# Hybrid attention, SSD and PEER block on one Trainium2 core: expert rows summed in 64x64 tiles, one ring for both tables, and a plan by VectorE load

## The chip, the cores and the metric

The kernel runs as one program on one core of one Trainium2 chip. The metric is the device time of one execution in microseconds (us), lower is better. One more execution of each kernel is recorded by the hardware profiler; its "span" is the time from the first to the last recorded instruction. Engines are named as in the profile: PE is TensorE, PEld its weight loads, DVE is VectorE, ACT is ScalarE, POOL is GpSimd, SP is SyncE.

## The reference, cut to what matters

One decoder layer over 1024 tokens of width 1024, all float32. The part that the change is about is the last one, a PEER mixer with a table of 16,384 rows `u` and as many rows `v`. For each token, 8 heads choose 16 experts each, so 128 slots a token:

```python
u_sel = jnp.take(u, eidx, axis=0)                                  # 128 rows of 1024 per token
act = jax.nn.gelu(jnp.einsum('thkd,td->thk', u_sel, xb), approximate=False) * g
v_sel = jnp.take(v, eidx, axis=0)
return jnp.einsum('thk,thkd->td', act, v_sel)
```

Ahead of it, per block of 128 tokens: a causal convolution and an SSD chunk; a sparse attention in which an index score picks the top 256 keys, then softmax attention over up to 1024 keys; an output projection, two RMS norms; and the choice of experts (16 lists of 128 scores, top 16 of each, then top 16 of 256 sums for each of 8 heads).

## The kernel before, in words

There are 8 token blocks of 128 tokens (one token a partition). A first part (projections of all blocks, spilled to DRAM) and the mixing of block 0 come first. From then on two things are woven together: `experts(b)`, the PEER sum of block b, and `mixing(b+1)`, all that has to be done for the next block before its experts are known.

`experts(b)` goes through 128 slots twice. A **u row** is one indirect DMA by POOL (L609, 128 rows of 4 KB, 512 KB in all, into one of six buffers), then one multiply and reduce by DVE (L1414) into a column of `dots`. When a head's 16 dots are there, ACT takes the gelu (L797) and DVE multiplies by the gates (L1402, "weights"). A **v row** is an indirect DMA (L625, one of four buffers of its own), a scaled identity by ACT (`diag`, L806, 128x128, four of them in turn), and on PE the product diag.T @ row added into two PSUM banks (`VB`), two calls of 512 columns (L1047). A float32 call is two LDWEIGHTS and two MATMUL instructions. After 128 slots ACT sums the squares (L784), takes a root (L713), DVE scales and adds (L1382 to L1385) and SP stores.

The order on each engine is written out by hand: `plan(PHASES)` makes a list of steps, each "u", "v" or "w" (a v row left over from the block before), with a stage number; `Weave.upto(stage)` lets the mixing generator of the engine go on to that stage between the steps. In mixing, stages 0 to 28 are convolution and SSD, 30 to 38 index scores, 39 to 115 the choice of 256 keys (32 rounds of MAX8 and MATCH_REPLACE8 on DVE, L1261 and L1264), 116 to 143 attention, 144 to 162 projections, 162 to 207 the choice of experts (DVE). Each of the six middle blocks has the same plan; 75 of the 128 v rows of a block are left to the next. POOL issues gathers in the order of the plan and waits for its buffer to come free; DVE waits for its row to land. Mixing uses PSUM banks 2 to 7, as `SB`, `TB`, `OB` and `XB`.

In attention each head has scores on PE (L979), a scale and mask by DVE (L1278), a row maximum by DVE (L1282), exp by ACT (L748), transposes, a copy by ACT (L755), and the product with the values (L985).

Of the kernel before, what the change touches and what calls it, by code (L numbers as in the profile page):

```python
# [6 lines left out]
ALU = mybir.AluOpType  # L7
# [7 lines left out]
P = 128  # L15
D = 1024
# [29 lines left out]
UR = 6  # L46
VR = 4
GR = 4
SHORT = TOPK // P
V_USED = SLOTS + 1  # L50
END = 1 << 30

# [6 lines left out]

PHASES = ((-1, 6, 4, 0), (28, 7, 16, 0), (38, 9, 4, 0), (116, 8, 51, 0), (117, 8, 0, 0), (144, 40, 0, 8),
          (148, 11, 0, 2), (149, 4, 0, 1), (151, 2, 0, 1), (152, 2, 0, 1), (155, 2, 0, 1), (156, 2, 0, 1),
          (159.6, 8, 0, 2), (160, 1, 0, 1), (162, 4, 0, 1), (206, 14, 0, 29), (207, 0, 0, 5))
FIRST_PHASES = ((-1, 30, 0, 0), (28, 14, 0, 12), (116, 2, 0, 0), (144, 28, 0, 6),
                (148, 12, 0, 2), (149, 4, 0, 1), (156, 8, 0, 4), (159.6, 8, 0, 2), (160, 1, 0, 1), (162, 4, 0, 1),
                (206, 17, 0, 22), (207, 0, 0, 2))
LAST_PHASES = ((0, 17, 75, 0), (0, 8, 0, 0), (0, 103, 0, 93), (0, 0, 0, 35))
LEFT = sum(w for _, _, w, _ in PHASES)  # L70


def plan(phases):


    steps, done, stage = [], [0, 0, 0], -2.0
    for end, *counts in phases:
        base, total = list(done), sum(counts)
        for i in range(total):
            k = max(range(3), key=lambda k: (base[k] - done[k] + counts[k] * (i + 1) / total, -k))  # L80
            slot = done[k] + (SLOTS - LEFT if k == 1 else 0)
            done[k] += 1
            steps.append(("uwv"[k], slot, stage + (end - stage) * (i + 1) / total))
        stage = float(end)
    assert done[0] == SLOTS and done[1] in (0, LEFT) and done[2] in (SLOTS, SLOTS - LEFT)
    return steps


def moments(steps):


    at = {}
    u_steps = [i for i, step in enumerate(steps) if step[0] == "u"]
    for h in range(HEADS):

        n = h * PK + PK - 1 + UR
        i = u_steps[n] if n < SLOTS else min(u_steps[-1] + 4, len(steps) - 1)
        at.setdefault(i, []).append(("gelu", h))
        at.setdefault(i + 2, []).append(("weights", h))
    for i, (kind, slot, _) in enumerate(steps):  # L100
        if kind == "v" and slot % PK == 0:
            assert any(("weights", slot // PK) in at.get(j, ()) for j in range(i + 1)), slot
    first_v = next(i for i, step in enumerate(steps) if step[0] == "v")
    last_w = max([i for i, step in enumerate(steps) if step[0] == "w"] + [first_v - 9])
    at.setdefault(last_w + 1, []).append(("sum", 0))
    at.setdefault(last_w + 5, []).append(("finish", 0))
    at.setdefault(last_w + 14, []).append(("commit", 0))
    return at


class Signal:

# [7 lines left out]
    def at(self, b, k):  # L120
        return b * self.per + (k - self.first * self.per)

    def wait(self, eng, b, k):

        value = self.at(b, k)
        if not (isinstance(value, int) and value == 0):
            eng.wait_ge(self.sem, value)
# [43 lines left out]
def uses(ring, r):  # L171

    return len(range(r, SLOTS, ring))


def hybrid_block(nc, x, c, positions, w_ada, b_ada, pre_mix_g, post_mix_g, w_in, conv_w, conv_b, dt_bias,
# [3 lines left out]
    with ctx:  # L180
# [25 lines left out]
        causal = sb("causal", SEQ + 7 * P, BF16)  # L206
# [25 lines left out]
        ring = sb("ring", (UR + VR) * D)  # L232
        u_ring = [ring[:, i * D:(i + 1) * D] for i in range(UR)]
        v_ring = [ring[:, (UR + i) * D:(UR + i + 1) * D] for i in range(VR)]
        diag = [sb(f"diag{i}", P) for i in range(GR)]
# [7 lines left out]
        dtwi = sb("dtwi", NB * 16)  # L243
# [8 lines left out]
        negmax = sb("negmax", HEADS)  # L252
        psums = sb("psums", HEADS)
# [4 lines left out]
        idxu = sb("idxu", SLOTS, U32)  # L258
        idxv = sb("idxv", SLOTS, U32)
        gc = sb("gc", SLOTS)  # L260
        gsum = sb("gsum", HEADS)
        dots = sb("dots", SLOTS)
        gel = sb("gel", SLOTS)
# [34 lines left out]
        cbm = grid(T[:, 6424:6680], 2)  # L298
        zt = mix[:, 512:1024]
# [29 lines left out]
        VB, SB, TB, OB, XB = bank(0, 2), bank(2, 2), bank(4, 2), bank(6), bank(7)  # L329
# [58 lines left out]
        cbps = sig("cb_psum")  # L388
        seg = sig("seg_psum", 2)
# [16 lines left out]
        ptps = sig("probsT_psum", HEADS)  # L406
        ptc = sig("probsT_ready", HEADS)
# [23 lines left out]
        vused = sig("v_used", V_USED)  # L431
# [5 lines left out]
        u_in = [sem(f"u_in{r}") for r in range(UR)]  # L437
        v_in = [sem(f"v_in{r}") for r in range(VR)]
# [7 lines left out]
        s_turn = sem("turn_seen")  # L446

        FIRST, LOOP, FINAL = plan(FIRST_PHASES), plan(PHASES), plan(LAST_PHASES)
# [5 lines left out]
        def _(sp):  # L454
# [51 lines left out]
            with sp.Fori(4, NB - 1) as b:  # L506
                store_staging(b)
# [32 lines left out]
            with sp.Fori(1, NB - 1) as b:  # L540
# [11 lines left out]
        def _(pool):  # L552
# [21 lines left out]
            for i in range(HALF):  # L574
# [4 lines left out]
            made(pool.affine_select(out=causal, in_=causal, compare_op=ALU.is_ge, fill=NEG, base=7 * P,  # L579
                                    pattern=[[-1, SEQ + 7 * P]], channel_multiplier=1))  # L580
# [10 lines left out]
            with pool.Fori(1, NB) as b:  # L591
                a_h.wait(pool, b, 0)
                pool.dma_start(x1n, x_blocks[b]).then_inc(a_x.sem, 16)  # L593

            def experts(b, steps):

                prep.wait(pool, b, 1)
                dot.wait(pool, b, 0)
                pool.sem_inc(s_room, 1)
                pool.tensor_copy(idxu, idxn).then_inc(idxc.sem, 1)  # L600
                idxc.wait(pool, b, 1)
                pool.sem_inc(s_room, 1)
                for kind, n, _ in steps:
                    if kind == "u":
                        r = n % UR
                        if n >= UR:
                            dot.wait(pool, b, n - UR + 1)
                            pool.sem_inc(s_room, 1)
                        pool.indirect_dma_start(  # L609
                            out=u_ring[r], out_offset=None, in_=peer_u[0],  # L610
                            in_offset=bass.IndirectOffsetOnAxis(ap=idxu[:, n:n + 1], axis=0),
                        ).then_inc(u_in[r], 16)
                    else:
                        back = SLOTS if kind == "w" else 0
                        if n == 0:
                            vused.wait(pool, b, 0)
                            pool.sem_inc(s_room, 1)
                            pool.tensor_copy(idxv, idxn).then_inc(idxc.sem, 1)
                            idxc.wait(pool, b, 2)
                            pool.sem_inc(s_room, 1)  # L620
                        r = n % VR
                        if n >= VR:
                            vused.wait(pool, b, n - VR + 1 - (V_USED if back else 0))
                            pool.sem_inc(s_room, 1)
                        pool.indirect_dma_start(  # L625
# [5 lines left out]
            with pool.Fori(1, NB - 1) as b:  # L631
                experts(b, LOOP)
# [850 lines left out]
```

## Time and profile before

| | |
|---|---|
| three runs | 3955.24, 3962.09, 3978.26 us (median 3962.09) |
| profiled execution | 3975.52 us; its span 3973.9 us, mean granted PE clock 0.905 |
| busy in the span | PE 3065.3, PEld 1487.2, DVE 2518.2, POOL 2300.2, ACT 848.5 us |
| DMA | 1157.96 MB, mean 291 GB/s |
| first indirect DMA of the experts | 1.7 us after POOL's index copy (L600) at 564.0 us |

Busy time of an engine is the time with a recorded instruction on it; a MATMUL's end is modelled, so the pitch between starts says more than its duration. The DMA share is the mean busy share of the 16 DMA engines.

### The profile page before, as it was taken

What the parts mean: (1) busy time and instruction counts of PE and PEld (TensorE: products, weight loads), DVE (VectorE), ACT (ScalarE), POOL (GpSimd) and SP (SyncE); (2) the same over time, 40 slices, a digit from 0 to 9 for tenths busy, and PEclk for the clock granted to TensorE, in tenths of its full rate; (3) what the DMA queues carried; (4) which work ended last, traced back from release to release, by engine and by line L of the source; (5) the groups of instructions that cost most, each with busy time, mean ns of one, the idle gap of its engine ahead of it and who ended that gap; (6) DMA issues with size and microseconds to landing.
All of it is one profiled execution on the core that took longest, in us unless ns stands there. A gap on an engine that the chain in (4) does not pass through costs nothing.

```text
span 3973.9 us, 33726 instructions
## 1 busy us (share of the span) xinstructions
PE 3065.3 (77%) x9284; PEld 1487.2 (37%) x9284; DVE 2518.2 (63%) x5223; ACT 848.5 (21%) x1840; POOL 2300.2 (58%) x2125
## 2 busy tenths in 40 slices
PE   8999516868777877878787877787777878886767
PEld 5667412423243323433343334332443335332222
DVE  2423378785577657866777777877786887614441
ACT  1111202212222222121222222232212222111111
POOL 1000027765686657765776568655876477657774
PEclk9999657889889997999799988999899988999999
DMA  7421339988999889988998889988998799889997
GB/s 273 138 69 58 117 116 350 342 297 290 326 340 327 305 302 367 331 308 275 337 341 319 286 319 332 341 282 294 335 330 309 264 324 351 310 287 343 376 392 252
DMA packets 326537, 1157.96 MB, mean 291 GB/s; under 512 B 36805, under 2 KB 46021, under 8 KB 324297
## 3 DMA queue, kind: packets, MB, share of 16 engines
q0 software_dynamic: 296416, 1078.63, 76.1%
q1 hardware_dynamic: 29930, 77.18, 5.4%
q8 instruction: 73, 1.20, 0.1%
q14 instruction: 118, 0.97, 0.1%
HBM read 1140.98 MB, written 14.68 MB: 291 GB/s over the span
## 4 chain that ended last, share of the span: by engine, by line
PE 36%; DMA 27%; issue 15%; DVE 10%; POOL 7%; ACT 3%; POOLq 0%; ACTq 0%; SPq 0%; DVEq 0%
DMA ring<-in_peer_v,idxv 20%; PE ps L1047 19%; DMA ring<-in_peer_u,idxu 6%; PE ps L881 5%; POOL ring L609 4%; DVE ring L1414 4%; PE ps L889 3%; POOL ring L625 3%; PE ps L1014 2%; PE ps L1026 1%; PE ps L968 1%; PE ps L827 1%; PE ps L979 1%; PE ps L845 1%; PE ps L985 1%
## 5 line engine op out<-in xcount | busy, mean ns | idle before, releaser
L1047 PE MATMUL ps<-ring,diag 128*128 128x512 f32 x4096 | 2071.1, 645 | 718.0 <-DMA ring<-in_peer_v,idxv 551.7
L1414 DVE CUSTOM_DVE_ANT_0 ring<-ring,HX 128x1024 f32<-128x1024 f32 x1024 | 1245.7, 1223 | 893.8 <-DMA ring<-in_peer_u,idxu 884.4
L625 POOL DMA_INDIRECT ring<-in_peer_v,idxv x1024 | 1109.3, 1083 | 756.9 <-PE ps L1047 519.0
L1047 PEld LDWEIGHTS ps<-ring,diag 128*128 128x128 f32 x4096 | 764.3, 201 | 1886.5 <-issue 1276.6
L609 POOL DMA_INDIRECT ring<-in_peer_u,idxu x1024 | 1164.2, 1137 | 331.6 <-issue 275.3
L806 ACT ACTIVATE diag<-ident,wgt 128x128 f32<-128x128 f32 x1024 | 392.4, 398 | 1398.4 <-PE ps L1047 1374.0
L881 PE MATMUL ps<-W,ring 128*128 128x512 f32 (+4 forms) x640 | 206.7, 481 | 1.8 <-ACT ring L660 1.8
L600 POOL COPY idxu<-idxn 128x128 uint32<-128x128 uint32 x8 | 2.8, 355 | 308.3 <-DVE gn L1375 282.9
L1261 DVE MAX8 mx<-W 128x8 f32<-128x384 f32 (+5 forms) x192 | 171.6, 894 | 5.4
L1264 DVE MATCH_REPLACE8 W<-mx,W 128x384 f32<-128x384 f32 (+5 forms) x192 | 168.1, 876 | 0.0
L593 POOL DMA_DIRECT2D HX<-in_x x7 | 3.7, 531 | 256.9 <-DVE HX L1108 256.9
L881 PEld LDWEIGHTS ps<-W,ring 128*128 128x128 f32 x640 | 110.9, 192 | 98.4 <-issue 86.0
L827 PE MATMUL ps<-ident,W 128*128 128x128 f32 x288 | 60.3, 351 | 100.4 <-ACT W L748 100.0
L1026 PEld LDWEIGHTS ps<-W 128*128 128x128 f32 x1024 | 121.6, 197 | 13.1 <-issue 9.9
L1026 PE MATMUL ps<-W 128*128 128x128 f32 x1024 | 121.9, 281 | 2.2 <-ACT W L769 2.2
L1014 PE MATMUL ps<-W 128*128 128x512 f32 x256 | 119.8, 624 | 1.1 <-ACT W L758 1.1
L889 PEld LDWEIGHTS ps<-ring,W 128*128 128x128 f32 x1024 | 116.3, 193 | 2.5 <-issue 2.5
L889 PE MATMUL ps<-ring,W 128*128 128x128 f32 x1024 | 116.8, 277 | 0.0
L979 PE MATMUL ps<-KV,W 64*128 64x512 f32 (+3 forms) x192 | 94.6, 606 | 6.0 <-DVE W L1231 3.0
L827 PEld LDWEIGHTS ps<-ident,W 128*128 128x128 f32 x288 | 41.5, 176 | 139.2 <-ACT W L748 114.1
L985 PE MATMUL ps<-KV,W 128*128 128x64 f32 x576 | 89.0, 311 | 5.7 <-ACT W L755 5.7
L755 ACT COPY W<-ps 128x128 f32<-128x128 f32 (+7 forms) x64 | 40.9, 639 | 243.5 <-PE ps L985 233.3
(243 smaller groups left out, 2184.8 us busy)
## 6 DMA issues: line engine op xcount, KB each, us to landing
ring<-in_w_ada SPq DMA_DIRECT2D x32, 512.0 KB, 4.5
ring<-in_peer_u,idxu POOLq DMA_INDIRECT x1024, 6.2
ring<-in_peer_v,idxv POOLq DMA_INDIRECT x1024, 5.8
spill<-ring SPq DMA_DIRECT2D x8, 1280.0 KB, 4.5
ring<-in_w_ada SPq DMA_DIRECT2D x8, 1024.0 KB, 6.9
W<-spill SPq DMA_DIRECT2D x16, 512.0 KB, 5.7
W<-in_w_in SPq DMA_DIRECT2D x3, 2048.0 KB, 15.9
W<-in_w_in SPq DMA_DIRECT2D x1, 4128.0 KB, 24.8
```

Source lines behind the costliest of these rows:

```text
L609: pool.indirect_dma_start(out=u_ring[r], out_offset=None, in_=peer_u[0], in_offset=bass.IndirectOffsetOnAxis(ap=idxu[:, n:n + 1], axis=0), ...
L625: pool.indirect_dma_start(out=v_ring[r], out_offset=None, in_=peer_v[0], in_offset=bass.IndirectOffsetOnAxis(ap=idxv[:, n:n + 1], axis=0), ...
L806: sc.activation(diag[n % GR], ident, ACT.Copy, scale=wgt[:, n:n + 1]).then_inc(dg.sem, 1)
L827: last = te.transpose(dst[:, i * P:(i + 1) * P], src[:, i * P:(i + 1) * P], ident)
L881: last = te.matmul(bank(i)[:, at:at + width], hT[:, k, :], w_in_sb[:, k, col:col + width], start=(k == 0), stop=(k == KC - 1))
L889: last = te.matmul(bank(6 + t // 4)[:, t % 4 * P:(t % 4 + 1) * P], w_in_sb[:, k, C_XBC + t * P:C_XBC + (t + 1) * P], hT[:, k, :], start=(k ...
L1014: last = te.matmul(SB[:, j * 512:(j + 1) * 512], mixT[:, k, :], w_out_sb[:, k, j * 512:(j + 1) * 512], start=(k == 0), stop=(k == KC - 1))
L1026: last = te.matmul(SB[:, h * P:(h + 1) * P], w_q_sb[:, k, h * P:(h + 1) * P], h2T[:, k, :], start=(k == 0), stop=(k == KC - 1))
L1047: last = te.matmul(VB[:, j * 512:(j + 1) * 512], diag[n % GR], v_ring[r][:, j * 512:(j + 1) * 512], start=(n == 0), stop=(n == SLOTS - 1))
L1261: found = steps.count(ve.max(mx8, scores))
L1264: replaced = steps.count(ve.match_replace(scores, mx8, scores, TAKEN))
L1414: ve.tensor_tensor_reduce(u_ring[r], u_ring[r], h2c, 1.0, 0.0, ALU.mult, ALU.add, dots[:, n:n + 1]).then_inc(dot.sem, 1)
```

## The change

Four edits, made together.

1. **v rows in pairs, in 64x64 tiles.** The diagonal matrix of a slot is 128x64: two 64x64 diagonals, one on top of the other, from a doubled identity `ident2`. For two slots there are, for each 512 columns, four calls: each takes 64 rows of one v buffer and of its diagonal, and writes 64 partitions. Slot n goes top rows to top partitions of `VT` and low rows to low partitions of `VL`; slot n+1 goes top rows to the low partitions of `VT` and low rows to the top partitions of `VL`. `VT` and `VL` are two banks each. At the end ACT copies the two crossed halves to SBUF, and DVE adds the straight halves.
2. **One ring of eleven buffers** for u and v rows, taken in the order of the plan; eight diagonals instead of four.
3. **Mixing in PSUM banks 4 to 7.** Transposes of the probabilities go through one bank, four tiles at a time; scale, mask and row maximum are one DVE instruction; the mask is 128 columns wide.
4. **A plan for each block**, made by a function from the DVE work of each section of mixing: `CARRY` v rows (42 to 70) are left to the next block. Within a section u rows go where DVE has room, v rows fill the rest, two slots a step. All loops over blocks are written out. The index copies of POOL have two buffers each.

```diff
-UR = 6
-VR = 4
-GR = 4
+RING = 11
+GR = 8
+PAIRS = SLOTS // 2
+ROW_US = 1.42
+DOT_US = 1.31
+CARRY = (0, 42, 50, 56, 62, 66, 70, 70, 0)
+FOLD_GAP = 6
+LEAD = 1.14
-PHASES = ((-1, 6, 4, 0), (28, 7, 16, 0), (38, 9, 4, 0), (116, 8, 51, 0), (117, 8, 0, 0), (144, 40, 0, 8),
...
+def sections(nb):
+    if nb == 0:
+        return ()
+    wide = 0.16 + 0.133 * nb
+    index, select = (8.4 * wide, 64 * wide + 4) if nb > SHORT else (0.0, 0.5)
+    return ((8, 9, 9), (28, 11, 26), (38, index, 1.2 * index), (116, select, select),
+            (144, 8 * (wide + 0.2) + 2, 8 + 6 * nb), (162, 9, 48), (207, 58, 58))
...
+def plan(nb, carried, carry):
+    rows_u, rows_v = SLOTS, SLOTS + carried - carry
+    total = rows_u + rows_v
+    span = total * ROW_US
...
+    walls = [max(w, low * d) for _, d, w in parts]
+    walls = [w * span / sum(walls) for w in walls]
+    room = [max(w - 1.02 * d, 0.02 * w) for w, (_, d, _) in zip(walls, parts)]
...
 def moments(...)
+            at.setdefault(min(i + 2, needed), []).append(("gelu", n // PK))
+            at.setdefault(min(i + 4, needed), []).append(("weights", n // PK))
...
+    for what, later in (("fold", 1), ("add", 2), ("square", 3), ("scale", 5), ("commit", 14)):
+        at.setdefault(last + later, []).append((what, 0))
...
-        VB, SB, TB, OB, XB = bank(0, 2), bank(2, 2), bank(4, 2), bank(6), bank(7)
+        VT, VL, SB, TB = bank(0, 2), bank(2, 2), bank(4, 2), bank(6, 2)
+        PB, OB = bank(6), bank(7)
+        TOP, LOW_HALF = slice(0, P // 2), slice(P // 2, P)
...
+            def room(g):                                   # POOL
+                if g >= RING:
+                    kind, b, n = ORDER[g - RING]
+                    if kind == "u":
+                        dot.wait(pool, b, n + 1)
+                    else:
+                        vused.wait(pool, b, n // 2 + 1)
+                    pool.sem_inc(s_room, 1)
...
+            def fold(b):                                   # ACT
+                vused.wait(act, b, PAIRS)
+                sc.copy(fsum[TOP, :], VT[LOW_HALF, :])
+                sc.copy(fsum[LOW_HALF, :], VL[TOP, :]).then_inc(folded.sem, 1)
+            def square(b):
+                fadded.wait(act, b, 1)
+                sc.activation(h2n, fsum, ACT.Square, accum_out=stat[:, 3:4]).then_inc(frsum.sem, 1)
...
-                        for j in range(2):
-                            last = te.matmul(VB[:, j * 512:(j + 1) * 512], diag[n % GR],
-                                             v_ring[r][:, j * 512:(j + 1) * 512], start=(n == 0), stop=(n == SLOTS - 1))
+                for j in range(2):                         # PE, two_slots(b, n)
+                    cols = slice(j * 512, (j + 1) * 512)
+                    for m, half, dst, outs in ((0, TOP, VT, TOP), (0, LOW_HALF, VL, LOW_HALF),
+                                               (1, TOP, VT, LOW_HALF), (1, LOW_HALF, VL, TOP)):
+                        last = te.matmul(dst[outs, cols], diag[(n + m) % GR][half, :], bufs[m][half, cols],
+                                         start=(n == 0), stop=(n == SLOTS - 2))
...
-                    mask = causal[:, bass.ds((NB - 1 - b) * P, nk)]
-                    steps(ve.tensor_tensor(scores, scores, mask, ALU.add))
+                    steps(ve.tensor_tensor(scores[:, nk - P:nk], scores[:, nk - P:nk], causal, ALU.add))
...
-                    ve.scalar_tensor_tensor(out=RL[h % 2][:, 0:nk], in0=SB[:, 0:nk], scalar=HD ** -0.5, in1=unseen,
-                                            op0=ALU.mult, op1=ALU.add).then_inc(sread.sem, 1)
+                    ve.tensor_tensor_reduce(RL[h % 2][:, 0:nk], SB[:, 0:nk], unseen, HD ** -0.5, TAKEN,
+                                            ALU.add, ALU.max, rowmax[:, h:h + 1]).then_inc(sread.sem, 1)
...
-                    ve.tensor_reduce(negmax[:, h:h + 1], RL[h % 2][:, 0:nk], AX.X, ALU.max, negate=True)\
+                    ve.tensor_scalar(negmax[:, h:h + 1], rowmax[:, h:h + 1], -1.0, None, ALU.mult)\
...
+            def add_halves(b):                             # DVE
+                folded.wait(vec, b, 1)
+                ve.tensor_tensor(fsum[TOP, :], fsum[TOP, :], VT[TOP, :], ALU.add)
+                ve.tensor_tensor(fsum[LOW_HALF, :], fsum[LOW_HALF, :], VL[LOW_HALF, :], ALU.add).then_inc(fadded.sem, 1)
```

## Rows read from the trace of the kernel before

**Rows 1.** The page: busy time, and the span in 40 equal slices (tenths).

```profile
PE 3065.3 (77%) x9284; PEld 1487.2 (37%) x9284; DVE 2518.2 (63%) x5223; ACT 848.5 (21%) x1840; POOL 2300.2 (58%) x2125
```

**Rows 2.** The 565 us before the experts, middle blocks, last block in two, the tail.

```profile
core 0: us, PE busy (x) PEld busy (x) DVE busy (x) ACT busy (x) POOL busy (x), PEclk, DMA share, GB/s
565.00:3437.70 2872.70, 2219.56 (x6258) 1030.13 (x6258) 2137.47 (x4511) 671.13 (x1402) 1937.93 (x1731) 0.90 0.90 319
3437.70:3650.00 212.30, 162.48 (x344) 62.25 (x344) 44.96 (x73) 38.49 (x93) 127.07 (x125) 0.95 0.88 303
3650.00:3900.00 250.00, 176.61 (x353) 62.31 (x353) 116.74 (x195) 35.96 (x94) 187.96 (x180) 0.97 0.99 380
565.00:3974.00 3409.00, 2616.47 (x7078) 1176.67 (x7078) 2301.84 (x4782) 759.52 (x1621) 2279.98 (x2063) 0.91 0.90 321
```

**Rows 3.** Who waited for whom in the whole span: us, times, longest.

```profile
ACT diag L806 <- PE ps L1047: 1374.0, 696, 8.5
DVE ring L1414 <- DMA ring<-in_peer_u,idxu: 884.4, 455, 11.5
PE ps L1047 <- DMA ring<-in_peer_v,idxv: 551.7, 395, 105.7
POOL ring L625 <- PE ps L1047: 519.0, 423, 7.3
```

**Rows 4.** The costliest groups: busy us, mean ns, idle before and its releaser.

```profile
L1047 PE MATMUL ps<-ring,diag 128*128 128x512 f32 x4096 | 2071.1, 645 | 718.0 <-DMA ring<-in_peer_v,idxv 551.7 <-ACT diag L806 163.2
L1414 DVE CUSTOM_DVE_ANT_0 ring<-ring,HX 128x1024 f32<-128x1024 f32 x1024 | 1245.7, 1223 | 893.8 <-DMA ring<-in_peer_u,idxu 884.4
L1414 DVE DVE_READ_ACCUMULATOR2_ANT dots<- 128x1 f32 x1024 | 84.7, 83 | 0.0
```

**Rows 5.** PE alone in order of time, four stretches: start, length, count.

```profile
944.81 7.11 PE L1047 MATMUL ps<-ring,diag 128*128 128x512 f32 x16 [1.08 <-DMA ring<-in_peer_v,idxv]
...
3072.45 1.99 PE L1047 MATMUL ps<-ring,diag 128*128 128x512 f32 x4 [1.33 <-ACT diag L806]
3074.37 2.00 PE L968 MATMUL ps<-KV,W 64*128 64x512 f32 x8
3077.46 1.98 PE L968 MATMUL ps<-KV,W 64*128 64x512 f32 x4 [1.10 <-ACT W L742]
...
3324.19 10.48 PE L1047 MATMUL ps<-ring,diag 128*128 128x512 f32 x16 [3.10 <-ACT diag L806]
...
3339.31 3.73 PE L1026 MATMUL ps<-W 128*128 128x128 f32 x32
```

**Rows 6.** Three stretches of 25 us in the middle blocks.

```profile
1150.00:1175.00 25.00, 20.09 (x47) 8.39 (x46) 20.41 (x31) 5.60 (x12) 19.82 (x18) 0.93 0.98 371
1500.00:1525.00 25.00, 18.75 (x57) 8.64 (x56) 22.59 (x39) 8.70 (x17) 19.82 (x18) 0.77 1.01 395
2925.00:2950.00 25.00, 19.61 (x43) 7.33 (x42) 24.54 (x126) 6.74 (x16) 17.42 (x16) 1.00 0.96 350
```

**Rows 7.** POOL in the last block, in order of time.

```profile
3699.60 0.94 POOL L609 DMA_INDIRECT ring<-in_peer_u,idxu  x1 [0.30 <-issue]
3700.85 1.02 POOL L625 DMA_INDIRECT ring<-in_peer_v,idxv  x1 [0.30 <-PE ps L1047]
```

**Rows 8.** The seventh block's stretch: all engines, then what DVE waited for.

```profile
3007.90:3437.70 429.80, 351.37 (x1026) 165.03 (x1026) 346.15 (x660) 108.73 (x212) 287.37 (x259) 0.92 0.89 313
...
DVE ring L1414 <- DMA ring<-in_peer_u,idxu: 65.8, 44, 11.4
```

**Rows 9.** DVE groups of that stretch which the change touches.

```profile
L1282 DVE TENSOR_REDUCE negmax<-W 128x1 f32<-128x1024 f32 x8 | 9.7, 1216 | 0.0
L1256 DVE TENSOR_TENSOR W<-W,causal 128x1024 f32<-128x1024 f32 x1 | 1.2, 1219 | 0.0
```

**Rows 10.** The end of the execution, all engines in order of time.

```profile
3965.28 1.02 ACT L784 ACTIVATE W<-ps 128x1024 f32<-128x1024 f32 x1 [7.75 <-PE ps L1047]
3966.41 1.28 ACT L713 ACT_TABLE_LOAD   x1
3969.63 1.22 DVE L1385 TENSOR_TENSOR HX<-HX,ps 128x1024 f32<-128x1024 f32 x1
3970.88 0.35 SPq L527 DMA_DIRECT2D out_x<-HX  x1
```

**Rows 11.** DMA issues: count, KB each, median us from issue to landing.

```profile
ring<-in_peer_u,idxu POOLq DMA_INDIRECT x1024, 6.2
ring<-in_peer_v,idxv POOLq DMA_INDIRECT x1024, 5.8
```

More of the change, by code:

```diff
@@ L69 @@
[L69 to L86, printed above, removed]
@@ new lines, in moments @@
+def moments(steps, first, final):
+    at = {}
+    opens = {n // PK: i for i, (kind, back, n, _) in enumerate(steps) if kind == "v" and not back and n % PK == 0}
+    for i, (kind, _, n, _) in enumerate(steps):
+        if kind == "u" and n % PK == PK - 1:
+            needed = opens.get(n // PK, END)
+            assert needed > i
+            at.setdefault(min(i + 2, needed), []).append(("gelu", n // PK))
+            at.setdefault(min(i + 4, needed), []).append(("weights", n // PK))
+    for i, (kind, back, n, _) in enumerate(steps):
+        if kind == "v" and not back and n % PK == 0:
+            assert any(("weights", n // PK) in at.get(j, ()) for j in range(i + 1)), n
+    if first:
+        at.setdefault(5, []).append(("commit", 0))
+        return at
+    last = max(i for i, step in enumerate(steps) if step[0] == "v" and step[1])
+    for what, later in (("fold", 1), ("add", 2), ("square", 3), ("scale", 5), ("commit", 14)):
+        at.setdefault(last + later, []).append((what, 0))
+    assert final or (29 <= steps[last][3] and steps[last + 14][3] < 143)
@@ L120, in at @@
     def at(self, b, k):
+        if isinstance(self.per, tuple):
+            return sum(self.per[:b]) + k
         return b * self.per + (k - self.first * self.per)
@@ L125, in wait @@
         value = self.at(b, k)
-        if not (isinstance(value, int) and value == 0):
+        if value > 0:
             eng.wait_ge(self.sem, value)
@@ L168, in few_keys, with turns @@
     return isinstance(b, int) and b < SHORT
-def uses(ring, r):
-    return len(range(r, SLOTS, ring))
+def turns(nb):
+    return [(lo, min(lo + 4, nb)) for lo in range(0, nb, 4)]
+TURNS = tuple(HEADS * len(turns(b + 1)) for b in range(NB))
 def hybrid_block(nc, x, c, positions, w_ada, b_ada, pre_mix_g, post_mix_g, w_in, conv_w, conv_b, dt_bias,
@@ L231, in hybrid_block @@
         T = W[:, 16384:16384 + 7168]
[L232 to L235, printed above, removed]
+        ring = sb("ring", RING * D)
+        rows = [ring[:, i * D:(i + 1) * D] for i in range(RING)]
+        HP = P // 2
+        ident2 = sb("ident2", HP)
+        diag = [sb(f"diag{i}", HP) for i in range(GR)]
         HX = sb("HX", 4 * D)
@@ L505, in _ @@
             late_loads(3, 0, 2)
-            with sp.Fori(4, NB - 1) as b:
+            for b in range(4, NB - 1):
                 store_staging(b)
@@ L539, in _ @@
             x_load(1)
-            with sp.Fori(1, NB - 1) as b:
+            for b in range(1, NB - 1):
                 xbc_load(b + 1)
@@ L601, in experts @@
                 idxc.wait(pool, b, 1)
                 pool.sem_inc(s_room, 1)
-                for kind, n, _ in steps:
+                for kind, back, n, _ in PLANS[b]:
                     if kind == "u":
[L605 to L612, printed above, removed]
+                        gather("u", b, n, peer_u, idxu[b % 2])
@@ L630, in _ @@
[L630 to L633 removed]
+                        gather("v", b - back, n, peer_v, idxv[(b - back) % 2])
+                        gather("v", b - back, n + 1, peer_v, idxv[(b - back) % 2])
+            for b in range(NB):
+                experts(b)
         @block.scalar
@@ L695, in _ @@
                 project(b, True)
-            with act.Fori(4, NB - 1) as b:
+            for b in range(4, NB - 1):
                 project(b, True)
@@ L907, in _ @@
                 project(b, True)
-            with pe.Fori(4, NB - 1) as b:
+            for b in range(4, NB - 1):
                 project(b, True)
@@ L1167, in _ @@
                 project(b, True)
-            with vec.Fori(4, NB - 1) as b:
+            for b in range(4, NB - 1):
                 ropes.begin()
```

380 lines of the change are left out of this document (211 added, 169 removed).

## The prediction

> **What bounds the kernel now.** I read the page first, to see that no engine is full: PE is busy 77% of the span, DVE 63%, POOL 58% [rows 1]. Then the stretches. Before 565 us no expert row moves; that part stays. From 565 us to 3974, 3409 us, all 2048 rows of 512 KB (1024 u, 1024 v) are gathered: 1.66 us a row. DMA is there at a share of 0.90 and 321 GB/s, PE is busy 2616 of 3409 us [rows 2]. In the last block, where nothing is woven in, DMA reaches 0.99 and 380 GB/s, while its first part, nearly all left-over v rows, has 303 GB/s with PE at 162 of 212 us [rows 2].
>
> Then the waits, which name the two sides of the exchange: POOL waits 519 us for PE to free a v buffer, PE waits 552 us for v rows, DVE 884 us for u rows [rows 3]. So it is neither engine nor DMA alone. Where v rows stand close together, PE sets the pace and four v buffers can't hide the landing: issue to landing takes 5.8 us [rows 11], one slot on PE takes a quarter of 7.11 us, 1.78 us [rows 5], and POOL 0.94 us plus a pause of 0.30 us to the next issue [rows 7]. One buffer turns in 0.94 + 5.8 + 1.78 = 8.5 us, four give a row in 2.1 us, against 1.38 us at 380 GB/s. Where u rows stand close together, six buffers turn in 0.94 + 6.2 + 1.3 = 8.4 us, 1.4 us a row: no loss. The kernel alternates between the two limits, and time is lost in the v-heavy parts.
>
> **TensorE's tiles, the term that decides.** Before, two slots are 4 calls, 8 MATMULs of 512 columns: half of 7.11 us, 3.56 us, once the stream runs [rows 5]. After, two slots are 8 calls, 16 MATMULs of the same 512 columns, on 64 rows and 64 columns of the array. If none overlaps the pair costs 7.11 us; if all four quadrants work at once it costs what four MATMULs in a row cost, 1.98 us alone [rows 5]. That is the price from both sides. The trace has one half of the answer. L968 alternates heads between the two row halves, and where two heads stand together 8 MATMULs of 64x512 take 2.00 us, as 4 of them alone take 1.98 [rows 5]. So two row halves run wholly at once, though each head's four MATMULs stand together in the program: a queued matmul does not wait for the one ahead if that holds the other half. Nothing in the trace uses half of the columns; with row halves alone the pair costs 8 MATMULs again, 3.56 to 3.9 us. I take 1.98 us, by the nearest row, and keep 3.9 for a rival.
>
> The Trainium skill ("TensorE: Matmul & The Clock Gate", Part 3: Packing small matmuls) says that matmuls start and end strictly in program order, and also that column tiles pack as row tiles do (three gave 2.38 times). By the strict order, the second pass of each float32 call would hold back the next tile's first, and the pair would cost more than before; rows 5 speak against it, since there 8 ran in the time of 4. By its packing figures my value stands.
>
> Issue of instructions could be the next limit: 32 MATMULs and their loads took 3.73 us [rows 5], 0.117 us each, so 16 take 1.87 us, below 1.98. Where the clock was low for a part, 16 MATMULs took 10.48 us instead of 7.11 [rows 5]; at 1.2 GHz, half of the full clock, a pair would take near 4 us. PE work after 565 us becomes 2616 - 2071 [rows 2, 4] = 545 for mixing, plus 512 x 1.98 = 1014: 1559 us instead of 2616, under 60% of what is left even so. PE leaves the path; at half clock throughout (about 3100 us) it would return, but a low clock comes in this trace with an idle PE, so it would mend itself.
>
> **The ring.** Eleven buffers in plan order: one row in flight turns in 0.94 + 6 + at most 2 = 9 us, and 11 x 1.4 us are 15 us. Six us of slack to a late consumer, for u and v alike; the 2.1 us a row of v-heavy parts goes. Its cost is that a late v pair now also holds back u rows.
>
> **What then sets the pace: DMA.** In the middle blocks the best stretches of 25 us (some 25 of 120 have 350 GB/s or more, at a share of 0.95 or more) lie between 350 and 395 GB/s; I take 371, between the two [rows 6]. 524,288 bytes at 371 GB/s are 1.413 us; bounds are 1.498 at 350 and 1.38 at 380. POOL issues one in 0.94 + 0.31 = 1.25 us [rows 7], so it isn't the bound. Per block there are also 2.36 MB of spill loads, x and out: 6.4 us.
>
> **DVE.** A dot is 1.223 + 0.083 us [rows 4], 128 of them 167 us a block. The fullest block has DVE busy 346 us of 430 and waiting for DMA 66 [rows 8], so 364 us would be its time with no row late. The change takes off 9.7 us of row maxima (for 8 tiny negations, about 0.1 us each) and about 2 of 2.4 us of masks [rows 9], and adds 8 accumulator reads of 0.083 [rows 4] and two half-height adds of 1.22 us, as long as a full one since time goes by columns [rows 10]: -8 us, 356. DMA needs for that block 256 x 1.413 + 6 = 368. They tie within 3%; in earlier blocks DVE has 10 to 60 us less. This is why I add something for blocks six and seven, 10 us together. Were DVE the later one, DMA would stall at each block's end, since POOL has to wait for the new indices.
>
> **Chains that are new.** At the turn of a sum: ACT copies two halves (about 1.0 us each, as the 1.02 of a full square [rows 10]), DVE adds two (2.4), ACT squares (1.0), root with a table load (1.6), scale. DVE waits in order for ACT twice there, some 5 us; PE's next sum waits for the adds, with six steps of u rows put in between. Queued behind DVE are dots, behind them POOL's free buffers: 6 us of slack cover most; I charge 5 us a block, 35. The gelu comes two steps after its last dot and the weights two more: ACT needs 1.28 for a table and 0.2; with two u steps (2.6 us) between it is covered, with v pairs between it isn't, up to 1.8 us for each of 64 heads. I charge it at nothing while DMA leads; uncovered it is 14 us a block. Issues of SP (out, x) keep their order and distance, nine steps from scale to commit. Diagonals are half as wide, and eight deep: ACT waited for PE, not PE for it, in 1374 us [rows 3]. Attention on four banks: DVE and PE alternate more tightly with ACT's copies; hidden by PE's new idle time, nothing. Written-out loops: nothing, POOL's pause of 0.30 us stays.
>
> **Sum, in the profiled execution's own time.** Start 564. First seven blocks: rows before the last block are 2048 - (128 + 70 + 128) = 1722; x 1.413 = 2433, + 7 x 6.4 = 45, + 35 + 10: 2523. Last block: 326 rows at 380 GB/s, 1.38: 450 (before, 331 rows took 520: the v rows at its start lose their 303 GB/s). Tail: from the last issue to the end 16 us before, plus copies and adds 4: 20. Total 3557, + 1.6 outside the span. The profiled execution was 0.34% above the median of the runs (3975.5 against 3962.1), so a run takes 3546 us.
>
> **Rivals.**
> - *DMA gives no more than its mean.* 319 GB/s at a share of 0.90 [rows 2] are 354 at a share of one: 1.481 us a row, 1722 x 1.481 + 47 + 45 = 2642; total 3676, a run 3665. Against it: 371 and more is seen with DVE at 20 of 25 us [rows 6]. For it: such stretches are short.
> - *DVE and its waits lead.* 356 + 14 + 8 = 378 in the seventh block, and the three fullest blocks 15 to 25 us over DMA's time: about 60 us, 3610.
> - *Column halves don't overlap, or order is strict.* A pair at 3.9 us: PE is at 512 x 3.9 + 545 = 2540, as loaded as before (2616). Only the ring gains, at most half of the 519 us that POOL waited for PE: 3750.
> - *Slower: the tiles run one after the other.* A pair of 7.11 us: 512 x 7.11 = 3640, + 545 + 564 + 20 = 4770. It decides from a pair of (3409 - 20 - 545) / 512 = 5.6 us on. Against it stand the 8 MATMULs in 2.00 us; for it, that no 64-column tile is in the trace.
> - *No change at all*, 3962: if DMA's share of 0.90 were a full queue already. The last block's 0.99 speaks against it.
>
> **Chances.** Mine 0.60, DMA mean 0.15, DVE's waits 0.12, half overlap 0.06, no overlap 0.04, no change 0.03. Likeliest 3546, by itself 3460 (380 GB/s all along, no charge for chains: 564 + 2048 x 1.38 + 45 + 20 = 3455, and a run 12 less, as floor) to 3620. The range takes in the two next cases: 3450 to 3690. Half a per cent, 20 us, is what a measurement of this kernel tells from no change; faster by more 0.91, within it 0.02, slower 0.07.
>
> **What would show it.** A pair's 16 MATMULs in about 2 us, and PE near 1600 us busy after the start. The mean distance between gathers 1.44 us instead of 1.66, GB/s of the middle blocks 360 to 370, the stretches alike in v-heavy and u-heavy parts. POOL's wait for PE gone; DVE's wait for u rows below 300 us, least in the seventh block. If pairs take 3.5 us or more at full clock the first step is wrong; if PE is fast and the pace is still above 1.48, it is DMA or DVE, told apart by whether DVE waits for rows in the late blocks.

## The result and the profile after

The changed kernel takes 3817.21 us (median of 4 runs, 3806.1 to 3817.91), the kernel before 3968.41 in the same comparison; the ratio is 0.9614, 95% interval 0.9578 to 0.9651. It is faster, by 151 us, where 416 were forecast, and lies 127 us above the range. The profiled execution took 3806.1 us, its span 3804.4.

The page of the changed kernel, its busy line (to [rows 1]):

```profile
PE 2479.2 (65%) x13380; PEld 1125.6 (30%) x13380; DVE 2462.1 (65%) x5304; ACT 742.4 (20%) x1871; POOL 2346.8 (62%) x2128
```

Its stretches (to [rows 2]): the seven blocks with mixing woven in, then the last block with the tail, then 300 us inside that block. Columns as there.

```profile
566.30:3354.50 2788.20, 1775.62 (x9578) 745.50 (x9579) 2076.45 (x4578) 585.53 (x1432) 2004.14 (x1736) 0.76 0.91 330
3354.50:3804.40 449.90, 255.33 (x1600) 71.20 (x1600) 170.99 (x280) 67.14 (x220) 325.66 (x328) 0.80 0.97 383
3400.00:3700.00 300.00, 166.77 (x1016) 45.82 (x1008) 132.66 (x219) 42.02 (x142) 227.97 (x231) 0.81 1.02 404
```

So the miss has a place. The start is 566 us as forecast (564), the last block with its tail 450 (forecast 450 + 20), the middle 2788 instead of 2523: 265 us, more than the 247 by which the whole span (3804 for 3557) was missed. Its PE is far from full, and its DMA share is 0.91, hardly more than the 0.90 before.

PE alone, two pairs of slots in the last block (to [rows 5]):

```profile
3524.14 1.95 PE L1134 MATMUL ps<-ring,diag 64*64 64x512 f32 x16 [3.11 <-DMA ring<-in_peer_v,idxv]
3527.98 1.95 PE L1134 MATMUL ps<-ring,diag 64*64 64x512 f32 x16 [1.89 <-DMA ring<-in_peer_v,idxv]
```

Sixteen MATMULs in 1.95 us, for the forecast 1.98: all four quadrants work at once. The tiles do what they should.

Who waited for whom (to [rows 3]):

```profile
PE ps L1134 <- DMA ring<-in_peer_v,idxv: 805.4, 330, 10.4
DVE ring L1511 <- DMA ring<-in_peer_u,idxu: 503.2, 277, 7.1
POOL ring L677 <- PE ps L1134: 223.4, 177, 12.1
DVE W L1369 <- PE ps L1056: 183.9, 55, 8.0
POOL ring L677 <- DVE dots L1511: 63.5, 28, 7.5
```

POOL's wait for PE fell from 519 us to 223, and a new one is there: DVE stands 184 us ahead of the scale and mask of attention (L1369) until PE has the scores; before, the same place cost DVE 30 us. Behind DVE stand the dots, behind these POOL's free buffers.

That points to attention. I cut the middle at the first instruction of each section on DVE and counted the gathers (no view has this table; it is a count over the trace, seven blocks summed):

| section | before: us, rows, us a row | after | e2 |
|---|---|---|---|
| selection of 256 keys | 641, 346, 1.85 | 632, 426, 1.48 | 507, 333, 1.52 |
| attention | 794, 515, 1.54 | 558, 281, **1.98** | 723, 471, 1.54 |
| output projection to lists | 305, 199, 1.53 | 298, 172, **1.73** | 334, 212, 1.58 |
| lists of experts | 530, 293, 1.81 | 777, 495, 1.57 | 596, 393, 1.52 |
| start of a block, SSD, index scores | 605, 364, 1.66 | 524, 348, 1.50 | 486, 313, 1.55 |

The v-heavy sections, selection and lists, gained 0.37 and 0.24 us a row. Attention lost 0.44 us a row, and the projections behind it 0.20. The attention stretch of the seventh block, before and after, all engines:

```profile
3202.30:3324.10 121.80, 89.89 (x308) 49.07 (x306) 98.35 (x154) 37.37 (x56) 95.80 (x79) 0.80 0.93 337
```

```profile
3122.90:3226.90 104.00, 87.39 (x308) 49.84 (x308) 59.62 (x114) 31.77 (x53) 61.46 (x52) 0.67 0.76 261
```

After, DVE works 60 of 104 us and DMA moves 261 GB/s, in a stretch only 18 us shorter. The new plan put 52 rows there instead of 78 (one of the 79 POOL instructions before is an index copy). The low clock is not what is new: over all seven stretches the mean granted clock was 0.75 before and is 0.75 after, though in the seventh it fell from 0.80 to 0.67.

### The profile page after: what moved, and what is told of

It is laid out like the page before. It is cut to its first block, busy times and chain, and to the rows that moved or that the text cites. A ratio compares the mean times of both kernels' runs of the same rounds, so it can differ in the third digit from the quotient of the medians.

```text
span 3804.4 us, 39966 instructions
## 1 busy us (share of the span) xinstructions
PE 2479.2 (65%) x13380; PEld 1125.6 (30%) x13380; DVE 2462.1 (65%) x5304; ACT 742.4 (20%) x1871; POOL 2346.8 (62%) x2128
## 4 chain that ended last, share of the span: by engine, by line
PE 34%; DVE 17%; issue 17%; DMA 15%; POOL 13%; ACT 4%; POOLq 0%; ACTq 0%; SPq 0%; DVEq 0%
POOL ring L677 13%; DMA ring<-in_peer_v,idxv 10%; PE ps L1134 9%; DVE ring L1511 6%; PE ps L957 5%; DMA ring<-in_peer_u,idxu 5%; PE ps L1108 3%; PE ps L1096 3%; PE ps L965 3%; PE ps L903 3%; PE ps L1056 2%; PE ps L1070 2%; DVE W L1353 1%; DVE mx L1350 1%; PE ps L1115 1%
## 5 line engine op out<-in xcount | busy, mean ns | idle before, releaser
L1134 PE MATMUL ps<-ring,diag 64*64 64x512 f32 x8192 | 1396.2, 814 | 1083.6 <-DMA ring<-in_peer_v,idxv 805.4
L1511 DVE CUSTOM_DVE_ANT_0 ring<-ring,HX 128x1024 f32<-128x1024 f32 x1024 | 1235.9, 1221 | 510.0 <-DMA ring<-in_peer_u,idxu 503.2
L677 POOL DMA_INDIRECT ring<-in_peer_v,idxv x1024 | 1160.5, 1133 | 399.3 <-issue 293.8
L1134 PEld LDWEIGHTS ps<-ring,diag 64*64 64x64 f32 x8192 | 370.7, 170 | 2025.6 <-issue 1593.6
L882 ACT ACTIVATE diag<-ident,wgt 128x64 f32<-128x64 f32 x1024 | 281.9, 337 | 744.7 <-PE ps L1134 736.1
L1369 DVE CUSTOM_DVE_ANT_0 W<-ps,W 128x128 f32<-128x128 f32 (+7 forms) x64 | 48.5, 758 | 184.2 <-PE ps L1056 183.9
L869 ACT ACTIVATE dots<-dots 128x16 f32<-128x16 f32 x64 | 13.8, 216 | 640.0 <-DVE dots L1511 639.8
L1070 PE MATMUL ps<-KV,W 128*128 128x64 f32 x576 | 112.7, 363 | 17.2 <-ACT W L822 17.2
L1056 PE MATMUL ps<-KV,W 64*128 64x512 f32 (+3 forms) x192 | 112.5, 708 | 7.6 <-DVE W L1322 7.6
L1070 PEld LDWEIGHTS ps<-KV,W 128*128 128x128 f32 x576 | 101.9, 268 | 49.6 <-ACT W L822 38.5
```

The lines of the kernel that those rows point to most:

```text
L677: pool.indirect_dma_start(out=buf, out_offset=None, in_=table[0], in_offset=bass.IndirectOffsetOnAxis(ap=index[:, n:n + 1], axis=0)).then_ ...
L882: sc.activation(diag[m % GR], ident2, ACT.Copy, scale=wgt[:, m:m + 1]).then_inc(dg.sem, 1)
L1056: last = te.matmul(SB[:, part], qT[half, h // 2, :], kT[half, part], start=True, stop=True)
L1070: last = te.matmul(OB[:, h * HD:(h + 1) * HD], PT[:, j, :], vv[:, j, h // 4 * HD:(h // 4 + 1) * HD], start=(j == 0), stop=(j == nb - 1))
L1134: last = te.matmul(dst[outs, cols], diag[(n + m) % GR][half, :], bufs[m][half, cols], start=(n == 0), stop=(n == SLOTS - 2))
L1511: ve.tensor_tensor_reduce(buf, buf, h2c, 1.0, 0.0, ALU.mult, ALU.add, dots[:, n:n + 1]).then_inc(dot.sem, 1)
```

## The experiments

Each ran against the kernel before on the same chip; ratios are to it. Differences between experiments are of medians; as the kernel before itself took 3968 to 3981 us in these comparisons, some 15 us between two experiments tell nothing.

**e7: the chain of attention alone.** One edit:

```diff
-            (144, 8 * (wide + 0.2) + 2, 8 + 6 * nb), (162, 9, 48), (207, 58, 58))
+            (144, 1, 8), (162, 9, 48), (207, 58, 58))
```

> The changed kernel with the plan's attention section cut to some 6 rows a block; the other sections get what is left. It measures the chain of attention by itself. If the chain bounds the stretch (theory B): with 281 rows less some 200, the seven stretches stay near 400 us or more, the fullest block near 80 us, and the run is 100 to 200 us slower than the changed kernel. If rows set the length (they queue on PE at 3.8 us a pair and on DVE), the stretches fall well below 300 us and the run is within 50 us of the changed kernel.

4019.18 us (ratio 1.0081, 1.0053 to 1.0109), 202 us over the changed kernel. The seven attention stretches held 134 rows instead of 281 and took 548 us instead of 558, well over the "400 us or more" that theory B asked for. So most of their length does not come from the rows: it is the chain of attention, the instructions that wait for one another from head to head. The comparison isn't quite clean, since the mean clock in the stretches fell too, from 0.75 to 0.65. Why the chain is that long stands in PE's order of time in the seventh block of e7, one head and the next transposes:

```profile
3384.50 3.78 PE L1056 MATMUL ps<-KV,W 64*128 64x512 f32 x4
3388.21 1.12 PE L903 MATMUL ps<-ident,W 128*128 128x128 f32 x4
3390.00 3.67 PE L1070 MATMUL ps<-KV,W 128*128 128x64 f32 x16 [0.68 <-ACT W L822]
3393.47 1.06 PE L903 MATMUL ps<-ident,W 128*128 128x128 f32 x4
```

and in its stretch as a whole (PE clock is the third column from the right):

```profile
3329.30:3435.70 106.40, 90.99 (x276) 55.47 (x276) 27.38 (x55) 22.88 (x40) 21.38 (x21) 0.58 0.34 119
```

The four MATMULs of a head's scores take 3.78 us where [rows 5] has 1.98 for the same: the granted clock is 0.58, most of the time at its 1.2 GHz level. Scores, two sets of transposes and the values are 9.6 of 10 us a head. (The last head's values and the output projection are 37 of the 106 us.) What came before: in the selection ahead of attention, seven blocks together, PE is busy 55% of the time at a mean clock of 0.71 in e7, against 86% at 1.0 in the kernel before. In the heads themselves PE is busy 61 of 69 us, and the clock stays at 0.50.

**e2: the plan's times of two sections.**

```diff
-            (144, 8 * (wide + 0.2) + 2, 8 + 6 * nb), (162, 9, 48), (207, 58, 58))
+            (144, 8 * (wide + 0.2) + 2, 38 + 8.4 * nb), (162, 9, 62), (207, 58, 58))
```

> The changed kernel with other times for two sections in the plan: attention 38 + 8.4 x nb us instead of 8 + 6 x nb, projections 62 instead of 48, the lengths that they have in the trace of the changed kernel. Theory B: DVE and DMA work there while the chain waits; the pace in these sections falls from 2.0 and 1.7 us a row to about 1.5, the run gets 80 to 130 us faster, about 3710. Theory A: the chain's instructions stand behind more dots and pairs and get longer with them; 0 to 60 us faster. Theory C: as A, since each pair added costs PE up to 3.8 us at 1.2 GHz.

3655.04 us, ratio 0.9171 (0.9121 to 0.9221): 162 us less than the changed kernel, more than the 80 to 130 of theory B. The 0 to 60 us that theories A and C gave this edit are out: rows laid into the chain's time are nearly free. The seventh block's attention stretch is now

```profile
2979.30:3112.60 133.30, 101.49 (x352) 57.15 (x344) 105.39 (x189) 34.12 (x53) 105.10 (x85) 0.62 0.92 331
```

85 rows in 133 us, at the same low clock, and DVE busy 105 of them. The pace is even over all sections (table above), 1.52 to 1.58 us a row.

**e1: scores ahead of the exp, and e3: both.** The swap on PE:

```diff
-                    sexp.wait(pe, b, h + 1)
-                    turn_probs(h, 0)
                     if h < HEADS - 1:
                         scores(h + 1)
+                    sexp.wait(pe, b, h + 1)
+                    turn_probs(h, 0)
```

> The changed kernel with one swap on PE: a head's scores are issued ahead of the wait for the exp of the head before and its transposes, as in the kernel before. Theory A (the order of the chain: scores, DVE, exp, transposes now follow one another with nothing overlapped): the seven attention stretches, 558 us in all, shrink to 420 to 470, the run gets 70 to 130 us faster, about 3710. Theory B (the chain is as long as before, the plan gives the stretch too few rows): 20 to 60 us. Theory C (PE at 1.2 GHz, full of its own work there): under 40 us, PE's share in the stretches goes to 90% and the granted clock stays below 0.8.

> Both edits. If A and B are two names of one loss, no more than the better of them (about 3710). If they add: 150 to 200 us faster than the changed kernel, 3620 to 3670, with the pace of the middle blocks at 1.45 to 1.5 us a row.

e1 took 3817.34 us (ratio 0.9593), e3 3659.05 (0.9199): nothing, alone or on top of e2. The attention stretches stayed at 561 us. Theory A, the order of the chain, is out. Theory C has its gain (under 40 us) and its clock (0.74 in these stretches), but PE is busy 83% of them, not 90.

**e6: keep PE busy for its clock.**

```diff
                         scores(h + 1)
+                    ptc.wait(pe, b, len(cuts) * h)
+                    for _ in range(2):
+                        te.matmul(PB, ident, P1[:, 0:512], start=True, stop=True)
                     sexp.wait(pe, b, h + 1)
```

> The swap of e1 plus two float32 calls a head on PE (four MATMULs of 512 columns, 1.7 us at 2.4 GHz, written to the bank that the transposes overwrite) in the place where PE waits for the exp. Nothing that is computed changes. Theory C (a PE that idles falls to 1.2 GHz and is then the bound of attention): the granted clock in the attention stretches rises from about 0.7 to over 0.85, and they shrink by 50 us or more in all against e1. Otherwise the filler, 56 x 1.7 = 95 us at full clock, lengthens them by 30 to 100 us.

3862.64 us (ratio 0.9686, 0.9654 to 0.9719), 45 us more than e1. The mean granted clock in the attention stretches rose from 0.74 to 0.89, and they grew from 561 to 602 us. The clock rose as theory C had it, but the stretches did not shrink. 95 us of filler added 41, so the better clock gave about 54 back (an estimate from these two numbers), less than it cost. It cannot be bought this way.

**e4 and e10: what the tiles are worth.** 128x128 diagonals again, on the changed kernel and on e2 (e10 has both edits):

```diff
-GR = 8
+GR = 4
...
-                    for m, half, dst, outs in ((0, TOP, VT, TOP), (0, LOW_HALF, VL, LOW_HALF),
-                                               (1, TOP, VT, LOW_HALF), (1, LOW_HALF, VL, TOP)):
-                        last = te.matmul(dst[outs, cols], diag[(n + m) % GR][half, :], bufs[m][half, cols],
-                                         start=(n == 0), stop=(n == SLOTS - 2))
+                    for m in range(2):
+                        last = te.matmul(VT[:, cols], diag[(n + m) % GR], bufs[m][:, cols],
+                                         start=(n == 0 and m == 0), stop=(n == SLOTS - 2 and m == 1))
```

> The changed kernel with 128x128 diagonals and 128-row calls for the two slots of a step, into one pair of banks; four diagonals, the rest (ring, plan, banks, order) as changed. It tells what the tiles are worth. If the pair was the bound before: PE gets 1000 us more to do at full clock (3.6 us a pair for 1.9), and the run is 200 to 400 us slower than the changed kernel, slower than the kernel before. If the tiles are worth little since DMA and the attention chain set the pace: within 80 us of the changed kernel. Theory C adds: the granted clock rises from 0.78 to about 0.9, and the attention stretches get shorter, not longer.

> The kernel of e2 (wider sections) with 128x128 diagonals as in e4. In the changed kernel the tiles were worth 112 us (3929 against 3817). If the attention chain had hidden part of PE's gain there, they are worth more once the chain's time is filled with rows: the run takes 3800 to 3900, 150 to 250 us over e2. If the worth is the same, about 3770.

e4: 3928.77 us, ratio 0.9873 (0.9827 to 0.992), clock 0.894. e10: 3790.23, ratio 0.9543 (0.9479 to 0.9608). The tiles are worth 112 us in the changed kernel, between the two cases expected, and 135 in e2's plan, less than the 150 to 250 expected. So most of the 1057 us that I meant to take off PE was never on the path. The rest of the change (ring, plan, banks) brought 1.3% by itself (0.8 to 1.7). The gain in the selection comes from this rest alone: e4 has 1.49 us a row there with 128x128 tiles, the changed kernel 1.48. No run tells ring and plan apart here.

e4 also shows what the clock is worth, in two heads of its seventh block, neither with a pair of v rows in it:

```profile
3243.72 1.98 PE L1056 MATMUL ps<-KV,W 64*128 64x512 f32 x4
3245.64 0.66 PE L903 MATMUL ps<-ident,W 128*128 128x128 f32 x4
3246.97 2.00 PE L1070 MATMUL ps<-KV,W 128*128 128x64 f32 x16 [0.68 <-ACT W L822]
3249.52 0.66 PE L903 MATMUL ps<-ident,W 128*128 128x128 f32 x4 [0.56 <-ACT W L815]
3250.11 1.98 PE L1056 MATMUL ps<-KV,W 64*128 64x512 f32 x4
...
3267.19 3.78 PE L1056 MATMUL ps<-KV,W 64*128 64x512 f32 x4
...
3277.15 3.78 PE L1056 MATMUL ps<-KV,W 64*128 64x512 f32 x4
```

From scores to scores a head takes 6.4 us at a granted clock of 1.0 and 10.0 at 0.5. The last guess of theory C missed all the same: with the mean clock in attention at 0.82 for 0.75 the seven stretches got longer, 579 us for 558, since the pairs of v rows in them keep PE busy 171 us instead of 101.

**e5 and e11: eight and ten buffers on e2.**

```diff
-RING = 11
+RING = 8
```

(ten in e11; the SBUF of the other buffers stays unused.)

> The kernel of e2 with eight buffers in the ring instead of eleven. By the prediction's count one row turns in 9 us, so eight give a row in 1.13 us and leave 2 us of slack for late consumers instead of 6: 50 to 150 us slower than e2 if this slack was doing the work that I gave it, within 20 us if DMA's pace at 0.94 share is the bound whatever the ring.

> The kernel of e2 with ten buffers. With eight the run was 210 us slower, the last block 509 us for 448. If a row's buffer really turns in 12.5 us (509 / 326 rows x 8) and not in the 9 us of the prediction, ten give 1.25 us a row and the last block stays at 448 to 455, DMA's own pace; but the middle blocks, where consumers come late, lose 30 to 80 us against e2. If eleven are already enough everywhere: within 20 us of e2.

Eight: 3864.88 us (0.9706); ten: 3695.67 (0.9286); eleven: 3655.04 (0.9171). Eight cost 210 us, more than the 50 to 150 expected. The last block took 509 us for 326 rows; without the 21 us of tail that is 1.50 us a row, so a buffer turns in about 12 us, not in the 9 that I had added up (the expectation of e11 has 12.5, with the tail in it). Where the other 3 us go no run shows. With ten the last block took 456 us and the run lost 41, about as expected. At the forecast pace of 1.413 us a row, eleven buffers leave 3.5 us of slack, and the eleventh is still worth 41 us.

**e8: the plan's time for a row.** e2 with `ROW_US = 1.52` for 1.42.

> The kernel of e2 with the plan's time for a row at 1.52 us, the pace that e2 showed, instead of 1.42. The plan moves some u rows from attention to the selection and the lists (56 for 65 in the fullest block). If what is left in e2 is DMA's own pace, it stays within 15 us of 3655; if it is the fit of rows to sections, 20 to 50 us faster.

3665.52 us (0.9202, 0.917 to 0.9233): within 15 us of e2, as expected if the fit was not what cost.

**e12 and e13: what holds up POOL.** In e2, POOL's waits are nearly gone. POOL in e2, 600 to 3000 us, grouped (busy, mean ns, idle before and its releasers; "issue" is the fixed 0.3 us ahead of each):

```profile
L677 POOL DMA_INDIRECT ring<-in_peer_u,idxu x785 | 913.1, 1163 | 277.9 <-issue 220.6 <-PE ps L1134 34.4 <-DVE dots L1511 18.4
L677 POOL DMA_INDIRECT ring<-in_peer_v,idxv x780 | 866.6, 1111 | 308.4 <-issue 209.6 <-PE ps L1134 47.2 <-DVE dots L1511 47.1
```

Busy and "issue" are 2210 of 2400 us: the issue of gathers is now the bound, and it takes 1.14 us each on average where [rows 7] shows 0.94. POOL and DVE of e2 side by side show where the rest goes (L1511 is the dot; L1388, too, reads two operands from SBUF):

```profile
2705.30 0.97 POOL L677 DMA_INDIRECT ring<-in_peer_u,idxu  x1 [0.30 <-issue]
2706.58 1.99 POOL L677 DMA_INDIRECT ring<-in_peer_u,idxu  x1 [0.30 <-issue]
2708.87 1.98 POOL L677 DMA_INDIRECT ring<-in_peer_u,idxu  x1 [0.30 <-issue]
```

```profile
2706.53 1.22 DVE L1388 TENSOR_TENSOR HX<-HX,W 128x1024 f32<-128x1024 f32 x1
2707.66 1.22 DVE L1511 CUSTOM_DVE_ANT_0 ring<-ring,HX 128x1024 f32<-128x1024 f32 x1
...
2708.81 1.22 DVE L1511 CUSTOM_DVE_ANT_0 ring<-ring,HX 128x1024 f32<-128x1024 f32 x1
2709.95 1.22 DVE L1511 CUSTOM_DVE_ANT_0 ring<-ring,HX 128x1024 f32<-128x1024 f32 x1
```

An issue that begins just after a two-operand DVE instruction has begun takes a microsecond more; the one at 2705.30, begun just ahead of a dot, does not. Over e2's middle (600 to 3000 us, counted from the trace), 697 issues that begin while a dot runs average 1.33 us, 165 with nothing on DVE 0.946, and 189 that overlap only MAX8 and MATCH_REPLACE8, which read one operand, 0.946. The held issues follow one pattern: begun 0.2 us into a dot they take 1.8 us, begun 0.9 us into it 1.1, so that in the middle case they end 2.04 us after the dot's start. It looks as if the issue waits out the dot and then takes its 0.95 us. The kernel before has the same pattern. Two causes were to be told apart: DVE's second operand, or full DMA queues.

```diff
-                        ve.tensor_tensor_reduce(buf, buf, h2c, 1.0, ...
+                        ve.tensor_tensor_reduce(buf[:, 0:512], buf[:, 0:512], h2c[:, 0:512], 1.0, ...
```

> The kernel of e2 with each dot over 512 of the 1024 columns: the other half of every dot product is left out, so the output is another. The gathers are the same, DVE's 1.22 us a dot become 0.6. In e2 POOL issues 96 of 100 gathers 0.31 us after the last, so its own time, 1.14 us on average for 0.94 at best, sets the pace. Theory D (an issue is held up while DVE reads two operands from SBUF): the mean falls to about 1.05, the pace from 1.54 to 1.42 us a row, the run gets 100 to 200 us faster. Theory E (the issue is held up by full DMA queues): the mean stays at 1.14 or rises, and the run gains less than 40 us.

```diff
-                pert(ve.tensor_copy(h2c, h2n))
+                pert(ve.tensor_copy(VL, h2n))
...
-                        ve.tensor_tensor_reduce(buf, buf, h2c, 1.0, ...
+                        ve.tensor_tensor_reduce(buf, VL, buf, 1.0, ...
```

> The kernel of e10 (128x128 diagonals, wider sections), which leaves two PSUM banks free, with the block's h copied there, so that each dot reads its row from SBUF and h from PSUM. The same values are computed and DVE takes as long. Theory D: POOL's mean issue falls from 1.14 to 1.00 or less in the middle blocks, since MAX8 and its like, which read one operand from SBUF, never held one up (0.946); the run gets 50 to 150 us faster than e10 (3790) as far as PE lets it. Theory E: no change in either, within 20 us.

e12: 3451.97 us (0.8675, 0.8641 to 0.8709), mean issue 1.004 us, pace 1.412 us a row, 378 GB/s in the middle, all near what theory D gave. DMA's share rose from 0.94 to 0.98 and the issues got shorter, which speaks against theory E; but DVE was relieved as well, so the 203 us are not those of the issues alone. e13 changes the operand only. e13: 3677.93 us (0.9248, 0.9219 to 0.9277), 112 us less than e10. POOL over the same 2400 us, e10 and then e13:

```profile
L677 POOL DMA_INDIRECT ring<-in_peer_u,idxu x765 | 896.4, 1172 | 309.4 <-issue 219.8 <-PE ps L1133 73.6 <-DVE dots L1510 10.5
L677 POOL DMA_INDIRECT ring<-in_peer_v,idxv x750 | 831.6, 1109 | 330.1 <-issue 205.1 <-PE ps L1133 104.4 <-DVE dots L1510 15.1
```

```profile
L677 POOL DMA_INDIRECT ring<-in_peer_v,idxv x780 | 759.1, 973 | 421.6 <-issue 200.0 <-PE ps L1133 173.2 <-DVE dots L1510 42.9
L677 POOL DMA_INDIRECT ring<-in_peer_u,idxu x776 | 753.1, 971 | 423.3 <-issue 208.0 <-PE ps L1133 154.5 <-DVE dots L1510 58.1
```

The same arithmetic in the same DVE time, one operand moved from SBUF to PSUM, and the mean issue falls from 1.14 to 0.97 us; the 648 issues that begin while a dot runs average 0.95. That is theory D, shown: dots with both operands in SBUF held POOL's issues up. What remains in e13 is POOL waiting for PE again, whose pairs cost 3.6 us there. Both edits at once, tiles and h in PSUM, weren't tried: the tiles take the two banks that h would need.

The Trainium skill ("SBUF — State Buffer", SBUF: two separate sides) says that VectorE and GpSimd share a pair of SBUF ports as an exclusive lock, taken by a VectorE instruction with two SBUF inputs against a GpSimd one that reads SBUF. The measurements agree for the side that waits here, the issue: 1.33 against 0.95 us by that operand alone, and no effect of MAX8. No hold the other way is seen: the 739 dots of e2 that begin during an issue take 1.22 us, as the others do.

## Why the prediction was wrong, point by point

- **TensorE's tiles**: right. Pair 1.95 us for 1.98. The strict order of matmuls, by which a pair would have cost over 3.56, did not show. PE's busy time, forecast near 1600 us after the start, was 2031, with the mean clock of the execution down from 0.905 to 0.78.
- **"A low clock comes in this trace with an idle PE, so it would mend itself"**: it did not. The clock was 0.76 from 566 us on, and in the heads of e7 it stays at 0.50 while PE is busy 61 of 69 us.
- **"DMA sets the pace", and "POOL issues one in 0.94 + 0.31 = 1.25 us, so it isn't the bound"**: this step failed first. I took POOL's best case, from two rows of a stretch in which DVE's dots stand apart, and DMA's 371 to 380 GB/s as a ceiling. The same trace had the means, 600 to 3000 us of the kernel before:

```profile
L609 POOL DMA_INDIRECT ring<-in_peer_u,idxu x744 | 858.2, 1153 | 242.1 <-issue 205.1 <-PE ps L1047 23.4 <-DVE dots L1414 10.2
L625 POOL DMA_INDIRECT ring<-in_peer_v,idxv x691 | 759.2, 1099 | 512.6 <-PE ps L1047 344.6 <-issue 143.4 <-DVE dots L1414 19.7
```

  That is 1.127 us, 1.43 with the pause, above the 1.413 of the forecast before anything was changed. DMA moved 404 GB/s in the last block of the changed kernel, at 1.31 us a row. In the middle, POOL's mean issue is 1.155 us (1.14 in e2), 1.46 with its pause; with late buffers a row takes 1.55 outside attention. Outside attention the middle took 2230 us for 1441 rows; at 1.413 they would take 2036, and 90 us more were in the sum for loads, turns and late blocks: about 104 of the 265 us.
- **"Attention on four banks: hidden by PE's new idle time, nothing"**: this failed most. I costed the chain's instructions and never set the rows that the plan puts into the section against the length that the chain has. 281 rows at 1.413 us are 397 us; the chain takes 558: 161 us, the rest of the 265. e7 shows that the chain is nearly that long without them, e2 that its time can be filled, for 162 us. The idle time that was to hide it is not there: PE is busy 84% of these stretches. Nor did the change make the clock low there, as it was 0.75 before too; then 515 rows covered the chain.
- **The ring**: right that the v-heavy loss ends (selection 1.85 to 1.48 us a row, 1.49 in e4 without the tiles), wrong in size. A buffer turns in about 12 us, not 9, so the slack is 3.5 us, not 6.
- **Diagonals: "ACT waited for PE, not PE for it"**: [rows 4] already has PE waiting 163 us for diagonals. In the changed kernel it is 270 us, 94 of them ahead of the first pair of all, where the kernel before waits 106 for its first v row. No run tells what the rest costs.
- **DVE ties with DMA in the late blocks**: DVE's busy time was as counted, 332 us in the seventh block (346 less 8 was forecast), but the block took 427 us, not 368. DVE's wait for u rows in the whole span, forecast below 300 us, is 503, 23 of it in this block; there DVE also stood 32 us waiting for the scores. Its real price was another: its dots slow the gathers.
- **The turn of a sum and the tail**: right in the parts that the end of the execution shows, two copies 2.0 us and two adds 2.4; the last block with its tail took 20 us less than forecast. What the turns inside the middle cost was not measured.
- **The rivals**: "DMA gives no more than its mean" (3665) had the pace nearest, by the wrong cause; none had attention.

## What to carry to other kernels

Where a hand-made plan lays rows into sections, compare for each section the rows' time with the length of the dependent chain, at the clock that the trace shows for that section; a section with too few rows runs at the chain's pace, and the gain made elsewhere is lost there. Read the issuing engine's mean time under load, not its best one, before calling it off the path. Two operands of a VectorE instruction, both in SBUF, cost the gathers issued by GpSimd beside it.

## What the hardware showed that was not expected

An indirect DMA issue of 128 rows took 0.946 us beside one-operand DVE work (e2) and 1.33 us on average, up to 2.02, when it began while a dot ran that reads two operands from SBUF; with one operand moved to PSUM it took 0.95 (e13). Relieving PE of a fifth of its busy time went with a fall of its mean granted clock from 0.905 to 0.78, and to 0.58 in the seventh block's attention where little else ran (e7). Four 64x64 tiles at once have no visible price: 1.95 us for sixteen float32 MATMULs of 512 columns.
